# Modulation loads in the query steps, low halves on VectorE and scaled one-hots on ScalarE in a two-layer mixer kernel

### What does this kernel compute?

```python
q = (hb @ w_q).reshape(n, PEER_HEADS, 2, PEER_DK_HALF)
s = jnp.einsum('nhpk,pek->nhpe', q, keys)
v_top, i_top = lax.top_k(s, PEER_TOPK)
cand = (v_top[:, :, 0, :, None] + v_top[:, :, 1, None, :]).reshape(n, PEER_HEADS, PEER_TOPK * PEER_TOPK)
sc, pos = lax.top_k(cand, PEER_TOPK)
i1 = jnp.take_along_axis(i_top[:, :, 0], pos // PEER_TOPK, axis=-1)
i2 = jnp.take_along_axis(i_top[:, :, 1], pos % PEER_TOPK, axis=-1)
e = i1 * N_KEYS + i2
g = jax.nn.softmax(sc.astype(jnp.float32), axis=-1).astype(hb.dtype)
a = jax.nn.gelu(jnp.einsum('nhkd,nd->nhk', u_tab[e], hb)) * g
return jnp.einsum('nhk,nhkd->nd', a, v_tab[e])
...
# each layer takes its modulation from here
mod = jnp.split(s_lat @ w_ada[l] + b_ada[l], 6, axis=-1)
```

### Which lines change?

In the first layer: the 14 modulation chunks are fetched into the buffers of the gathered rows, which are not in use yet, and multiplied in steps m = -4 to 9. The choices are turned at m = 10 and 19, so that the spread runs in m = 20 to 43. From m = 21 VectorE makes the low halves, GpSimd no longer. The multiplication of the one-hots by the weights moves from VectorE to ScalarE, eight scaled copies of 128x128 a group. Three row operations a step in the spread and three after it. In both layers `choose` does its candidate sums and its one-hot products over whole tiles instead of head by head.

```diff
-    turn_at = [12, 22] if gathered else [17]
+    turn_at = [10, 19] if gathered else [17]
-    on_pool = PH + spread_to if gathered else PH + 8
+    on_pool = PH + spread_from + 1 if gathered else PH + 8
-    ada_from = spread_to + lead + (0 if nxt else 3)
+    ada_from = 4 - PH if gathered else spread_to + lead + (0 if nxt else 3)
+    ada_bank = 6 if gathered else 4
-            sb("two_units", [P, 2, nb, gsteps * 2 * stored], scope=tail)
+            ada_w = [rows.rearrange("p s d -> p (s d)").rearrange("p (k c) -> p k c", c=512)
+                     for rows in (u_rows[:, :, :], v_rows[:, :, :])]
-        ahead_dots, in_spread, after_spread = 2 * chunk, 2, 4
+        ahead_dots, in_spread, after_spread = 2 * chunk, 3, 3
...
+                if gathered:
+                    fetch_ada(0)
+                    fetch_ada(1)
                 for n in range(ring, first_v + lag - PH):
                     if n < first_v + ring:
                         fetch(n)
+                    if gathered:
+                        if 2 <= n - 4 < n_ada:
+                            fetch_ada(n - 4)
+                        if 0 <= n - 8 < n_ada:
+                            store_ada(n - 8)
...
                         pool.wait_ge(selected, 1)
+                        pool.wait_ge(row_copied, n_ada)
...
                 def spread(g):
-                    pe.wait_ge(hots_made, g + 1)
+                    pe.wait_ge(hots_scaled if gathered else hots_made, g + 1)
+                    if g == 0 and gathered:
+                        pe.wait_ge(row_copied, n_ada)
...
+                def scale_hots(g):
+                    act.wait_ge(hots_made, g + 1)
+                    for i in range(G):
+                        t = g * G + i
+                        last = act.activation(first[:, g % 2, i, :], first[:, g % 2, i, :], ACT.Copy, scale=choice[2][:, t:t + 1])
+                    last.then_inc(hots_scaled, 1)
...
                         for j, g in enumerate(groups_after(m)):
+                            if g == 0:
+                                scale_hots(0)
                             take_score(m, j)
+                            if g + 1 < n_groups:
+                                scale_hots(g + 1)
                             take_spread(g)
...
-                        for h in range(PH):
-                            last = dve.tensor_tensor(cand[:, u, h, TOPK:CAND].rearrange("p (a b) -> p a b", b=B8),
-                                                     tv[:, h, 0, 1:TOPK][:, :, None].broadcast_to([P, TOPK - 1, B8]),
-                                                     tv[:, h, 1, 0:B8][:, None, :].broadcast_to([P, TOPK - 1, B8]), ALU.add)
+                        last = dve.tensor_tensor(cand[:, u, :, TOPK:CAND].rearrange("p h (a b) -> p h a b", b=B8),
+                                                 tv[:, :, 0, 1:TOPK][:, :, :, None].broadcast_to([P, PH, TOPK - 1, B8]),
+                                                 tv[:, :, 1, 0:B8][:, :, None, :].broadcast_to([P, PH, TOPK - 1, B8]), ALU.add)
...
-                            for h in range(PH):
-                                hh = hot[:, u, h * TOPK:(h + 1) * TOPK, :]
-                                last = dve.tensor_tensor(hh, hh, topf[:, u, 2 * h + side, :][:, None, :].broadcast_to([P, TOPK, TOPK]), ALU.mult)
-                            chain(last)
+                            hh = hot[:, u, :, :].rearrange("p (h k) j -> p h k j", h=PH)
+                            names = topf[:, u, :, :].rearrange("p (h a) j -> p h a j", a=2)[:, :, side, :]
+                            chain(dve.tensor_tensor(hh, hh, names[:, :, None, :].broadcast_to([P, PH, TOPK, TOPK]), ALU.mult))
...
-                        g0, middle_op = groups_after(m)[0], ops_until(m) - 1
+                        g0, middle_op = groups_after(m)[0], ops_until(m) - 2
+                        if m > spread_from:
+                            split_later(PH + m)
                         make_hots(g0)
                         rows_of(ops_until(m - 1), middle_op)
                         make_hots(g0 + 1)
                         rows_of(middle_op, ops_until(m))
-                    for n in range(on_pool, first_v):
+                    for n in range(PH + spread_to, first_v):
                         split_later(n)
                         rows_of(ops_until(n - PH - 1), ops_until(n - PH))
-                    dve.wait_ge(row_copied, n_ada)
```

More of the change, by code:

```diff
@@ L1806, in peer @@
         if gathered:
-            sb("two_units", [P, 2, nb, gsteps * 2 * stored], scope=tail)
+            ada_w = [rows.rearrange("p s d -> p (s d)").rearrange("p (k c) -> p k c", c=512)
+                     for rows in (u_rows[:, :, :], v_rows[:, :, :])]
         else:
             sb("before_ada", [P, 3 * nb * gsteps * 2 * stored + 6 * aslots * dw], scope=tail)
-        ada_w = sb("ada_w", [P, 2, KD, 512], scope=tail)
+            both_chunks = sb("ada_w", [P, 2, KD, 512], scope=tail)
+            ada_w = [both_chunks[:, s, :, :] for s in range(2)]
         ada_b = K.junk[0:1, :].rearrange("p (s c) -> p s c", s=2)
@@ L1850, in peer @@
         names = ["w_in0", "w_in1", "w_in2", "w_in3", "keys_in", "hi_ready", "lo_ready", "lo_later", "scored", "freed", "key_scored", "sc_copied", "topped",
-                 "step", "shifted", "exped", "picked", "turned", "chosen", "hots_made", "paired", "copied",
+                 "step", "shifted", "exped", "picked", "turned", "chosen", "hots_made", "hots_scaled", "paired", "copied",
                  "g_stored0", "g_stored1", "s_stored0", "s_stored1", "s_stored2", "ada_in0", "ada_in1", "row_ready", "row_copied",
@@ L1857, in peer @@
                 (block, w_in0, w_in1, w_in2, w_in3, keys_in, hi_ready, lo_ready, lo_later, scored, freed, key_scored, sc_copied, topped,
-                 step, shifted, exped, picked, turned, chosen, hots_made, paired, copied,
+                 step, shifted, exped, picked, turned, chosen, hots_made, hots_scaled, paired, copied,
                  g_stored0, g_stored1, s_stored0, s_stored1, s_stored2, ada_in0, ada_in1, row_ready, row_copied,
@@ L1890, in fetch_ada @@
                     cols = slice(chunk * 512, (chunk + 1) * 512)
-                    sp.dma_start(ada_w[:, c % 2, :, :], K.dram["w_ada"][of][:, cols].rearrange("(k p) n -> p k n", p=P)).then_inc(ada_in[c % 2], 16)
+                    sp.dma_start(ada_w[c % 2], K.dram["w_ada"][of][:, cols].rearrange("(k p) n -> p k n", p=P)).then_inc(ada_in[c % 2], 16)
                     sp.dma_start(ada_b[:, c % 2, :], K.dram["b_ada"][of:of + 1, cols]).then_inc(ada_in[c % 2], 16)
@@ L1920, in _, with store_ada @@
                 lag = PH + 1 + ring
+                def store_ada(c):
+                    sp.wait_ge(row_copied, c + 1)
+                    for j in range(4):
+                        sp.dma_start(chunk_of(K, *layer_chunk(c), j), ada_row[32 * j:32 * j + 2, c % 2, :]).then_inc(row_stored[c % 2], 16)
+                if gathered:
+                    fetch_ada(0)
+                    fetch_ada(1)
                 for n in range(ring, first_v + lag - PH):
@@ L1935, in _ @@
                             fetch_weighted(first_tile)
-                    c = ada_after(m + lead)
+                    c = None if gathered else ada_after(m + lead)
                     if c is not None:
                         fetch_ada(c)
-                    c = ada_after(m)
+                    c = None if gathered else ada_after(m)
                     if c is not None:
-                        sp.wait_ge(row_copied, c + 1)
-                        for j in range(4):
-                            sp.dma_start(chunk_of(K, *layer_chunk(c), j), ada_row[32 * j:32 * j + 2, c % 2, :]).then_inc(row_stored[c % 2], 16)
+                        store_ada(c)
                 for s in range(2):
@@ L2048, in ada @@
                         pe.wait_ge(row_copied, c - 1)
-                    else:
+                    elif not gathered:
                         pe.wait_ge(chosen, pairs)
                         pe.wait_ge(copied, evicts * n_groups)
-                    column_tiles(pe, K.ps[4 + c % 2], K.s_cols, ada_w[:, c % 2, :, :], ada_b[:, c % 2, :], K.ones).then_inc(row_ready, 1)
+                    column_tiles(pe, K.ps[ada_bank + c % 2], K.s_cols, ada_w[c % 2], ada_b[:, c % 2, :], K.ones).then_inc(row_ready, 1)
                 for n in range(first_v):
@@ L2163, in take_ada @@
                         at = slice(32 * j, 32 * j + 2)
-                        last = act.activation(ada_row[at, c % 2, :], K.ps[4 + c % 2][at, 0:P], ACT.Copy)
+                        last = act.activation(ada_row[at, c % 2, :], K.ps[ada_bank + c % 2][at, 0:P], ACT.Copy)
                     last.then_inc(row_copied, 1)
@@ L2293, in make_hots @@
                     dve.tensor_tensor(first[:, g % 2, :, :], choice[0][:, at][:, :, None].broadcast_to([P, G, P]), numbers, ALU.is_equal)
```

(6 more changed lines are left out.)

### What does the profiler show before the change?

How to read it: one execution, slowest core, us unless ns; L and a number is a source line. 1 busy time by engine, 2 the same in 40 slices (tenths; PEclk the granted TensorE clock), 3 DMA queues, 4 the chain that set the end, 5 groups by cost and what they waited for, 6 DMA issues and landing times. The chain is left out here.

```text
span 4229.2 us, 60842 instructions
## 1 busy us (share of the span) xinstructions
PE 3850.3 (91%) x24822; PEld 3443.7 (81%) x24822; DVE 2808.7 (66%) x4251; ACT 1649.8 (39%) x2121; POOL 973.9 (23%) x415
## 2 busy tenths in 40 slices
PE   6999999988878999998898999999997987988798
PEld 5876779988867787777787999988877886977697
DVE  5725659899945777886845887646665645743674
ACT  3433233333322332333453445444434423533453
POOL 1322035666633433331432500000000040000000
PEclk9999999999989999998999999999998988989999
DMA  6422324577799999995444567788865303645264
GB/s 238 154 91 63 107 72 152 190 232 259 255 395 405 369 354 336 351 338 181 129 131 141 174 197 255 264 297 278 289 239 163 116 1 110 194 136 162 66 180 135
DMA packets 479808, 866.65 MB, mean 205 GB/s; under 512 B 24101, under 2 KB 320229, under 8 KB 460297
## 3 DMA queue, kind: packets, MB, share of 16 engines
q1 hardware_dynamic: 442666, 728.52, 50.4%
q0 software_dynamic: 36864, 134.23, 8.9%
HBM read 776.08 MB, written 86.59 MB: 204 GB/s over the span
## 5 line engine op out<-in xcount | busy, mean ns | idle before, releaser
L113 PE MATMUL bank<-hThi_l,pr_whi 128*128 128x256 f32 (+2 forms) x2304 | 734.6, 319 | 28.5 <-DVE pr_wlo L2216 16.6
L113 PE MATMUL bank<-hThi_l,pr_wlo 128*128 128x256 f32 (+2 forms) x2304 | 722.2, 313 | 0.0
L113 PE MATMUL bank<-hTlo_l,pr_whi 128*128 128x256 f32 (+2 forms) x2304 | 722.2, 313 | 0.0
L2105 ACT ACTIVATE pr_whi<-pr_w 128x2048 fp32r<-128x2048 f32 x270 | 515.6, 1910 | 349.3 <-DMA pr_w<-peer_v_in 322.6
L113 PE MATMUL bank<-pr_whi,pr_ahi 128*128 128x512 f32 x1280 | 505.9, 395 | 22.8 <-DVE pr_alo L2371 22.8
L113 PE MATMUL bank<-pr_wlo,pr_ahi 128*128 128x512 f32 x1280 | 503.6, 393 | 0.0
L113 PE MATMUL bank<-pr_whi,pr_alo 128*128 128x512 f32 x1280 | 503.6, 393 | 0.0
L113 PEld LDWEIGHTS bank<-hThi_l,pr_whi 128*128 128x128 f32 x2304 | 440.9, 191 | 42.0 <-DVE pr_wlo L2216 19.2
L113 PEld LDWEIGHTS bank<-hTlo_l,pr_whi 128*128 128x128 f32 x2304 | 441.2, 191 | 5.0
L113 PEld LDWEIGHTS bank<-hThi_l,pr_wlo 128*128 128x128 f32 x2304 | 440.3, 191 | 5.3
L1965 POOL TENSOR_TENSOR pr_wlo<-pr_w,pr_whi 128x2048 fp32r<-128x2048 f32 x69 | 347.3, 5034 | 417.7 <-ACT pr_whi L2105 417.7
(11 more groups left out here) (610 smaller groups left out, 9097.7 us busy)
## 6 DMA issues: line engine op xcount, KB each, us to landing
pr_w<-peer_u_in SPq DMA_DIRECT2D x128, 1024.0 KB, 5.5
pr_w<-peer_v_in SPq DMA_DIRECT2D x128, 1024.0 KB, 5.2
gu_w<-ffn_w_up_in SPq DMA_DIRECT2D x88, 512.0 KB, 4.8
gr_w<-w_in_in SPq DMA_DIRECT2D x32, 1024.0 KB, 5.4
pr_ada_w<-w_ada_in SPq DMA_DIRECT2D x14, 2048.0 KB
expert_scores<-pr_s SPq DMA_DIRECT2D x64, 384.0 KB, 8.4
dense_weights<-pr_buf SPq DMA_DIRECT2D x12, 2048.0 KB, 15.1
pr_gs<-expert_scores SPq DMA_DIRECT2D x64, 384.0 KB, 8.2
```

Of the source, the lines that this page charges most:

```text
L113: ins = pe.matmul(psum, a, b, start=first and i == 0, stop=last and i == len(terms) - 1)
L2105: act.activation(w_hi[:, n % slots, :, :], wt[:, n % ring, :, :], ACT.Copy).then_inc(hi_ready, 1)
```

### What were the times without the change?

| | before |
|---|---|
| median of 3 runs | 4232.01 us |
| profiled execution, its own time | 4230.98 us |
| its span | 4229.2 us |
| TensorE matmul busy, whole span | 3850.3 us (91%) |
| VectorE busy | 2808.7 us (66%) |
| ScalarE busy | 1649.8 us (39%) |
| GpSimd busy | 973.9 us (23%) |
| granted TensorE clock, mean | 0.955 of full speed |

### Faster or slower?

Change in run time: -1.6%.

The changed kernel takes 4169.19 us (4160.57 to 4172.84), against 4232.02 us of the kernel before in the same runs: a ratio of 0.9842, 95% interval 0.9827 to 0.9857, so about 1.6% faster. The profiled execution's span is 4168.4 us, 60.8 us less than before.

What follows compares the result with a forecast made beforehand. VectorE was taken to bound the spread and transfers the stretch behind it, with TensorE bounding the spread after the change. Terms of -30 (spread), -43 (modulation) and -3 (second layer) sum to -76 us: 4156 us, range 4130 to 4195.

Steps and rivals of the forecast that it cites:

- the excess of the first one-hot comparison: In the spread: the comparison's 2949 ns against 1312 for a same-size product was read as VectorE held up by GpSimd.
- The spread's size: First layer's spread: becomes TensorE-bound and gives back about 35 us, less some 5 for hand-offs.
- VectorE's step: In the spread: VectorE's work falls from 13.8 to 11.7 us a step, under TensorE's 12.3.
- ScalarE's products: In the spread: 16 scaled copies add 5.2 us to ScalarE's 5.3, 10.5 in all, still under the step.
- The copies: ScalarE's scaled copies in the spread: each priced at 326 ns, the time of a 128x128 copy.
- the modulation products: Moved ahead of the spread at unchanged TensorE time: some 43 of 50.7 idle us behind the spread come back.
- The prediction's case for the other side: Spread step stretches to about 16 us, TensorE waits at turns or for score weights: about 4245 us; slower had 0.05.
- the second layer: The choice in the second layer may give a few us, entered in the sum as 3 us.
- the shorter choice: In the first layer: the choice, made shorter, should be ready in time for the earlier turns; no size given.

### Why was the prediction right, and which of its terms were off?

**Outcome.** Forecast were 4156 us in a range of 4130 to 4195, with faster as by far the likeliest. Measured were 4169.19 us, a ratio of 0.9842 (0.9827 to 0.9857).

**Main cause: GpSimd's low halves held VectorE up.** The low half of a step's weights is what is left of them when the high half is taken off. GpSimd made it in the spread of the kernel before, the 24 steps in which TensorE spreads one-hot matrices into the dense table. The prediction read the excess of the first one-hot comparison (2949 ns against 1312 for a product of its size) as VectorE standing still under GpSimd's low half. That was right. With nothing changed but that VectorE makes the low halves in the spread, the kernel before goes from 4236.75 to 4192.49 us, a ratio of 0.9896 (0.9875 to 0.9916): 44 us, the larger part of the whole gain. In that run the comparison takes 1228 ns, and the spread goes from 320.3 to 282.1 us although VectorE has 54.8 us of low halves more in it. In the kernel before, a comparison that began at 996.58 us under a low half of GpSimd (995.57 to 1001.09) took 5.59 us; the next of the same line, with no low half under way, took 1.22 us. The Trainium skill, page "SBUF — State Buffer", section "Who interferes with whom", says that a VectorE instruction with two SBUF inputs contends with a GpSimd instruction that reads SBUF, that the port pair they share is an exclusive lock, and that issue order decides who blocks. The trace agrees with that rule: comparison and low half both have two SBUF inputs, and 5.59 us is about the rest of the low half (4.51 us) and one comparison.

**The spread's size was near.** Forecast were 30 us less after hand-offs; measured were 35 (320.3 to 285.3 us), with TensorE busy in 284.41 of 286 us. VectorE's step was put at 11.7 us, under TensorE's 12.3; it came to 245.62 / 24 = 10.2 us of work, and VectorE now waits 38.2 us for TensorE in the spread.

**ScalarE's products count for less than the low halves.** With the products of the one-hots by the weights put back on VectorE, all else as changed, the spread took 301 us instead of 285 (285.3 to 287.5 in the four profiles that leave it as changed), VectorE was busy in 300.33 of 302 us, and the time was 4180.72 us, with an interval (0.9834 to 0.9880) that overlaps that of the changed kernel. Their move pays for the third row operation of a step: with two, and VectorE making the low halves as the only change, the spread took 282.1 us and TensorE was busy in all of it (282.99 of 283 us). The copies were priced at 326 ns by an unscaled copy of the same size out of a PSUM bank; they took 390 ns, that is 16 x 0.39 = 6.2 us a step instead of 5.2. ScalarE, busy 222 of the spread's 286 us, had room for that. The Trainium skill, page "ScalarE: Activation LUTs", section "What ACT_TABLE_LOAD costs", puts a pointer operand at about 93 ns above an immediate; by its formula a scaled copy of 128 columns would be 186 + 93 + 107 = 386 ns, an estimate that the 390 ns bear out.

**The step that failed: the modulation products were taken to come early without a new wait.** The prediction put their move ahead of the spread at 43 us, as TensorE's idle time behind the spread that comes back. That part came: TensorE is idle there for 8 us instead of 51, and its wait of 40.4 us for the modulation weights is gone. But ahead of the spread it got a new wait of 25.4 us. With the modulation put back behind the spread the first value product came 18 us later in the profiles (1359.5 against 1341.3 us), not 43; the time was 4177.05 us, and its interval (0.9836 to 0.9874) overlaps that of the changed kernel, so the medians don't tell the two apart.

The new wait lies in the order of the transfer queue. Each turn fetches a modulation chunk, and that fetch waits until the chunk two before has been multiplied; behind it stands the store of an earlier chunk's rows. ScalarE takes each chunk's rows into one of two buffers, so it waited 73.6 us for those stores, and the next high half, GpSimd's low half and TensorE's step waited with it. With the store issued ahead of the fetch, and the weights still behind it, the time was 4145.67 us (a ratio to the kernel before of 0.9767, 0.9746 to 0.9788) and TensorE's wait 4.6 us. Fetching the chunk one turn later, which frees both, gave 4144.09 us (a ratio of 0.9781, 0.9762 to 0.9801). The prediction's case for the other side had TensorE wait for score weights behind the modulation loads; the wait came there, but from the stores.

With the store first, the first value product comes at 1317.5 us, 42 us before that of the kernel with the modulation behind the spread (ratios 0.9767 and 0.9855). Some 9 of these are a wait that only that kernel has: without the modulation products ahead, the choice isn't ready at the earlier turn, ScalarE waits 13.3 us for it, and TensorE's wait for low halves is 13.0 us. So the room in the transfers is worth 33 to 42 us once the wait is gone: the term was near its size, and what it lacked was the wait.

**What the terms leave.** Of the 61 us that the first value product came sooner in the profiles, 35 are the spread's and 18 the modulation's. The other 8 are put down to no part. Against its terms the forecast was 25 too high for the modulation and 3 for the second layer, and 5 too low for the spread. The total missed by only 13 us (76 against 63 by the medians), since gains that the sum did not have came on top; that is luck.

**The count of chunks was wrong.** The text before the prediction speaks of fourteen chunks and 28 MB, in steps up to m = 63. The first layer takes twelve, 24 MB in chunks of 2 MB, in steps m = 50 to 61 before and m = -4 to 7 after: the trace has 768 of their matmuls there, 64 a chunk. The other two belong to the second layer. No term of the sum was worked out from the count.

**The second layer gave nothing.** The prediction put 3 us there. From the second layer's first key matmul to its first spread matmul the traces show 164.9 us before and 164.5 after. In the first layer the shorter choice was done early in the changed kernel: the picked weights were ready at 740.7 us, and ScalarE took their exponential only at 776.5, in its own program order. With the modulation back behind the spread the slack was gone, and ScalarE waited for the choice. How much the shorter choice, the earlier turns and the third row operation are worth by themselves was not tried.

### What carries over to other kernels?

When an instruction's mean is far above its minimum, look at what the neighbouring engine does in just those instances: moving work onto the engine that looks full can make it faster, if the work was what blocked it. When transfers are moved to a stretch with room, the room in bytes is not enough: go through the queue's order entry by entry, and put the stores that someone waits for ahead of fetches that wait themselves. A move out of a stretch that transfers pace also lays open engine time that was hidden there: here the products came with 28 us of TensorE's time (11.6 + 11.6 + 4.7) ahead of the spread.

### What did the runs show that was not expected?

Ahead of the spread the waits also cost clock. The granted clock of that stretch was 0.96 in the changed kernel; with the fetch one turn later, it was 0.99. In the changed kernel TensorE waited 4.25 us for a low half until 693.06 us; from 693 to 698 us the granted clock was 0.50 (1.2 GHz, the lower of its two levels) and its matmuls of 128x384 took 0.52 us, then 0.33 again. The window with the fetch one turn later:

```profile
562.00:851.00 289.00, 282.92 (x2275) 261.66 (x2273) 213.51 (x823) 110.94 (x168) 143.94 (x31) 0.99 0.60 205
```

In the spread the transfers run at a share of 0.98 and 334 GB/s in the changed kernel, and TensorE still loses under 2 us of 286: a DMA share near 1 alone does not say that transfers set the pace.

GpSimd was held up as well. In the kernel before its low half took 4.58 us at the least and 5.50 us in the mean of the spread; the one that began at 1009.19 us, under a row operation of VectorE (1009.15 to 1010.37), took 5.61 us.
